# Turning the first norm's input by products with the diagonal of its row factors

## The chip, the cores and the metric

One Trainium2 chip, of which the kernel uses one core. The metric is the device time in microseconds of one execution of the whole program, read as the median of several runs. Five engines take part: TensorE (PE), ScalarE (ACT), VectorE (DVE), GpSimd (POOL) and SyncE (SP, which only issues DMAs here). They meet by semaphores alone.

## What is computed

One step of a two-layer decoder for 256 prompt tokens and 8 sample tokens of width 1024. Layer 0 is sparse attention, layer 1 a gated recurrence; each is followed by a gated feed-forward part, and each sub-layer has an RMS norm ahead of it. Only the first norm and the first projection matter here:

```python
def rmsnorm(x, g):
    xf = x.astype(jnp.float32)
    y = xf * lax.rsqrt(jnp.mean(xf * xf, axis=-1, keepdims=True) + RMS_EPS) * g.astype(jnp.float32)
    return y.astype(x.dtype)
...
    ap = rmsnorm(hp, norm_mix[i])
    asm = rmsnorm(hs, norm_mix[i])
...
    q, k, v, qi, ki, wi = jnp.split(a @ w_in, ATTN_SPLITS, axis=-1)
```

## The kernel before

**Layout.** Everything after the head is feature-major: a chunk is 128 features by 264 tokens (256 prompt tokens, then 8 samples), and there are eight chunks (`DC`). The input x arrives token-major, as two parts of 128 prompt tokens by 1024 (`xtok[:, 0]` and `xtok[:, 1]`) and one of 8 samples (`xsmp`), so it has to be turned. A product of f32 accuracy is made of three f16 products: activations are split into `aH` and `aL`, weights into `w_hi` and `w_lo`, and high x high, high x low and low x high are summed in PSUM.

**Units.** The work is a fixed list of units, each a block of 128 output columns of a weight. Unit u goes through SP (`load`, into one of four stage buffers), ACT (`hi(u)`: f16 high part, L593), DVE (`lo(u)`: f16 low part, L997), PE (24 products), and then ACT, DVE and POOL, which read the result out. A stage buffer is free again when the low part is made, so the loads follow DVE. Every engine has its own program written out in order, with waits on counts of semaphores; an instruction that waits holds up all behind it on its engine. Unit 2 is narrower (68 columns).

**The head.** SP issues x part 0 and part 1 (L474, L475), weights 0 to 2, the rope tables for the indexer (L478), weight 3, the other tables and further weights. ACT's queue issues the constants with the identity (L622), the samples (L623) and three small transfers of the page table and block numbers (L624 to L628), and then loads its table. POOL issues the norm weights as rows (L1949), sets `ones` (L1954), and waits for the page table to work out row numbers and gather index keys (L1957, L1959); after that it sets masks and small page sums.

The norm itself, in order:
- ACT squares the samples and x part 0 and sums them (L633, L635); DVE squares and sums x part 1 (L1019). One root over all three columns follows on ACT (L638), one reciprocal on DVE (L1022).
- ACT scales x part 0 by its row factors (L640), DVE scales part 1 and the samples (L1024, L1025). ACT then makes the high part of weight 0 (`hi(0)`, L641) and DVE its low part (`lo(0)`, L1026).
- PE runs 14 warming products of `ones` with itself (L1577), turns the norm weights (L1580), x part 1 (L1583), x part 0 (L1586) and the samples (L1591) by transposes, runs four more warming products, and waits until the samples' part of `aL` is made (`xs_split`).
- ACT reads the turned x out of PSUM times the norm weight into `aH` (L647 for chunks of prompt tokens, L651 for the samples of all chunks), DVE makes `aL` of the same chunks (L1033, L1037). Behind them come `hi` and `lo` of weights 1 to 3.
- PE makes unit 0 chunk by chunk (`chunk`, L1726 to L1728). Its first product waits for the low part of weight 0:

```python
                if c == 0:
                    pe.wait_ge(lo_done, place_in_line(u) + 1)
```

Unit 1 (`unit_low_last`, L1551 to L1555) takes its low part last; from unit 2 on `unit` (L1535 to L1541) is used.

**Later use of the factors.** At step 16 ACT makes the diagonals of the row factors, `rdiag`, by scaling the identity (L790, three instructions); at step 18 PE multiplies `ones` by them (L1806, L1807), which spreads the factors over all partitions (`r0T`). POOL's `scales` uses `r0T`, and also waits for `r0tok_done`. The raw x is not scaled elsewhere: `hT`, the residual, is kept scaled by the row factor and corrected by `eps0` and `r0z`.

**Counts of semaphores.** `rms_root` counts the roots of all norms, the first included, so whoever waits for a later norm's root waits for a number that includes those of the first. `x_turned` counts pairs of turned chunks.

Of the kernel before, what the change touches and what calls it, by code (L numbers as in the profile page):

```python
# [24 lines left out]
P = 128  # L25
# [62 lines left out]
WARM = 14  # L88
# [94 lines left out]
def build(nc, a, o):  # L183
    with ExitStack() as ctx:
# [23 lines left out]
        ss = sb("ss", [P, 3])  # L208
        rms = sb("rms", [P, 3])
# [164 lines left out]
        xn0, xn1, s_turned, x_turned = sem("xn0"), sem("xn1"), sem("s_turned"), sem("x_turned")  # L374
# [71 lines left out]
        def _(sp):  # L446
# [29 lines left out]
            for u in range(3):  # L476
                load_in(u)
            sp.dma_start(ca[:, CA_COSI:CA_W], a["const_a"][:, CA_COSI:CA_W]).then_inc(rope_i_in, 16)  # L478
# [101 lines left out]
        def _(act):  # L580
# [36 lines left out]
            def norm_root(k):  # L617
# [6 lines left out]
            act.dma_start(ptc[:], a["page_table"].rearrange("s g -> (s g)").unsqueeze(1).to_broadcast([2 * NS, 8]),  # L624
                          allow_slow_non_contiguous=True).then_inc(pages_in, 16)
            act.dma_start(blkc[:], a["const_a"][0:8, CA_IOTA:CA_IOTA + 1].unsqueeze(0).to_broadcast([2 * NS, 8, 1]),
                          allow_slow_non_contiguous=True).then_inc(pages_in, 16)
            act.dma_start(pt8[:], a["page_table"]).then_inc(pt_in, 16)  # L628
# [12 lines left out]
            hi(0)  # L641
# [87 lines left out]
            for u in range(LAST_STEP + 1):  # L729
# [258 lines left out]
        def _(dve):  # L988
# [20 lines left out]
            def norm_inverse(k):  # L1009
                dve.wait_ge(rms_root, k + 1)  # L1010
# [4 lines left out]
            v.tensor_reduce(lane[:], ident.rearrange("p (s r) -> p r s", s=NS), AX.X, ALU.add)  # L1015
            v.tensor_reduce(own[:], ident.rearrange("p (s r) -> p s r", s=NS), AX.X, ALU.add)
            dve.wait_ge(ones_set, 1)
            dve.wait_ge(x_in[1], 16)
            v.tensor_tensor_reduce(scratch[:, 2048:3072], xtok[:, 1, :], xtok[:, 1, :], 1.0, 0.0, ALU.mult, ALU.add,  # L1019
                                   ss[:, 1:2]).then_inc(ss_dve, 1)  # L1020
            dve.wait_ge(rms_root, 1)
            v.reciprocal(r0tok[:], rms[:]).then_inc(r0tok_done, 1)  # L1022
            dve.wait_ge(r0tok_done, 1)
# [1148 lines left out]
```

## Time and profile before

| | us |
|---|---|
| median of 3 runs | 592.01 |
| lowest and highest | 591.72, 592.43 |
| the profiled execution | 592.18 |
| its span, first to last instruction | 590.4 |

The profile is of one execution. A span is the time from the first to the last instruction of the program on the chip; the execution's own time has some 1.8 us around it. The engines' busy times in it are PE 579.4 us (98%), DVE 453.6 (77%), ACT 369.7 (63%), POOL 226.8 (38%). Matmuls overlap and their ends are modelled, so a PE that is busy all the time can still have small gaps between the starts of its products. In all rows below, times are in microseconds from the start of the span.

### The profile page before, as it was taken

The page shows a single profiled execution, that of the slowest core. Times are in us where ns is not written, and L with a number is a line of the kernel's source. Part 1 is how long each engine was busy: PE and PEld are TensorE (multiplying, and loading weights), DVE is VectorE, ACT ScalarE, POOL GpSimd, SP SyncE. Part 2 cuts the span into 40 slices and gives each one's busy share as a digit, 9 for nine tenths or more (in the row PEclk, how much of TensorE's full clock was granted, in tenths as well). Part 3 has the DMA queues.
Part 4 walks back from the last instruction along what each step waited for, and adds up shares of the span by engine and source line. Part 5 has one row for each costly group of instructions (what it writes and reads, how often), then busy time and mean ns, then how long its engine had stood idle before and what let it go on. Part 6 is the DMA issues. An engine that isn't in the chain of part 4 may idle for free.

```text
span 590.4 us, 12747 instructions
## 1 busy us (share of the span) xinstructions
PE 579.4 (98%) x5015; PEld 502.8 (85%) x5015; DVE 453.6 (77%) x904; ACT 369.7 (63%) x629; POOL 226.8 (38%) x230
## 2 busy tenths in 40 slices
PE   7999999999999999999999999999999999999995
PEld 7888889888888888888888888888888888888885
DVE  4899996666897778787778898789878777885542
ACT  6985566676765666575555788856756566654322
POOL 4241466713354544551000112273644555432220
PEclk9999999999999999999999999999999999999998
DMA  9959694329766766678997952065766666879602
GB/s 264 263 137 278 184 339 133 108 80 324 209 200 194 198 195 195 197 226 244 259 264 216 239 170 73 1 179 172 207 193 199 192 195 199 233 220 240 175 7 74
DMA packets 205420, 113.28 MB, mean 192 GB/s; under 512 B 5561, under 2 KB 202217, under 8 KB 205337
## 3 DMA queue, kind: packets, MB, share of 16 engines
q1 hardware_dynamic: 203169, 106.33, 63.9%
q0 software_dynamic: 1680, 5.79, 2.8%
q8 instruction: 40, 0.66, 0.5%
q10 hardware_dynamic: 512, 0.35, 0.2%
q14 instruction: 19, 0.16, 0.1%
HBM read 108.83 MB, written 3.86 MB: 191 GB/s over the span
## 4 chain that ended last, share of the span: by engine, by line
PE 92%; DVE 3%; POOL 1%; ACT 1%; issue 1%; DVEq 0%; ACTq 0%; POOLq 0%
PE acc L1538 25%; PE acc L1535 25%; PE acc L1541 25%; PE acc L1506 2%; PE acc L1726 1%; PE acc L1728 1%; PE acc L1727 1%; PE misc L1897 1%; PE acc L1561 1%; DVE w_lo L997 1%; PE misc L1663 1%; POOL hT L1930 1%; ACT w_hi L593 1%; PE misc L1642 1%; PE misc L1626 1%
## 5 line engine op out<-in xcount | busy, mean ns | idle before, releaser
L1535 PE MATMUL acc<-aH,w_hi 128*128 128x264 f16 (+1 forms) x886 | 244.5, 276 | 0.8 <-DVE work L1310 0.7
L1538 PE MATMUL acc<-aL,w_hi 128*128 128x264 f16 (+1 forms) x886 | 244.5, 276 | 0.0
L1541 PE MATMUL acc<-aH,w_lo 128*128 128x264 f16 (+1 forms) x886 | 244.5, 276 | 0.0
L997 DVE SCALAR_TENSOR_TENSOR w_lo<-stage,w_hi 128x1024 f16<-128x1024 f32 (+1 forms) x155 | 205.7, 1332 | 30.4 <-ACT w_hi L593 29.9
L593 ACT ACTIVATE w_hi<-stage 128x1024 f16<-128x1024 f32 (+1 forms) x155 | 171.1, 1109 | 32.4 <-PE acc L1541 25.2
L1535 PE MATMUL acc<-zH,w_hi 128*128 128x264 f16 x384 | 106.0, 276 | 0.0
L1538 PE MATMUL acc<-zL,w_hi 128*128 128x264 f16 x384 | 106.0, 276 | 0.0
L1541 PE MATMUL acc<-zH,w_lo 128*128 128x264 f16 x384 | 106.0, 276 | 0.0
L1538 PEld LDWEIGHTS acc<-aL,w_hi 128*128 128x128 f16 (+1 forms) x886 | 88.1, 99 | 13.5
L1535 PEld LDWEIGHTS acc<-aH,w_hi 128*128 128x128 f16 (+1 forms) x886 | 86.8, 98 | 14.5 <-issue 1.5
L1541 PEld LDWEIGHTS acc<-aH,w_lo 128*128 128x128 f16 (+1 forms) x886 | 88.1, 99 | 12.6
L2016 POOL TENSOR_TENSOR scratch<-work,r0z 128x264 f32<-128x264 f32 x44 | 65.5, 1488 | 75.2 <-ACT work L891 75.2
L2014 POOL COPY ftail<-scratch 128x10 f32<-128x10 f32 x44 | 49.1, 1116 | 35.3 <-DVE scratch L1328 35.0
L885 ACT ACTIVATE work<-scratch,fprm 128x264 f32<-128x264 f32 x44 | 26.7, 608 | 48.8 <-DVE scratch L1328 48.6
L1328 DVE TENSOR_TENSOR scratch<-acc,rinv 128x264 f32<-128x264 f32 x44 | 19.0, 432 | 39.3 <-PE acc L1541 39.2
L1535 PEld LDWEIGHTS acc<-zH,w_hi 128*128 128x128 f16 x384 | 37.6, 98 | 5.6
L1541 PEld LDWEIGHTS acc<-zH,w_lo 128*128 128x128 f16 x384 | 37.6, 98 | 5.6
L1538 PEld LDWEIGHTS acc<-zL,w_hi 128*128 128x128 f16 x384 | 37.6, 98 | 5.6
L891 ACT ACTIVATE work<-work 128x264 f32<-128x264 f32 x44 | 18.6, 423 | 35.0 <-DVE work L1341 35.0
L1946 POOL TENSOR_TENSOR sqsum<-sqsum,sq 128x264 f32<-128x264 f32 x18 | 16.0, 886 | 54.6 <-ACT sq L615 54.0
L607 ACT ACTIVATE aH<-hT,gcol 128x264 f16<-128x264 f32 x24 | 12.3, 514 | 32.7 <-DVE hT L1361 18.2
L2046 POOL TENSOR_TENSOR area<-area,scratch 128x264 f32<-128x264 f32 x16 | 17.6, 1102 | 31.4 <-DVE area L1081 31.4
(421 smaller groups left out, 951.7 us busy)
## 6 DMA issues: line engine op xcount, KB each, us to landing
stage<-in_w_ffn_up SPq DMA_DIRECT2D x88, 512.0 KB, 4.7
stage<-in_w_ffn_down SPq DMA_DIRECT2D x32, 704.0 KB, 5.7
stage<-in_w_attn_in SPq DMA_DIRECT2D x22, 512.0 KB, 6.6
stage<-in_w_rec_in SPq DMA_DIRECT2D x16, 512.0 KB, 4.9
stage<-in_w_attn_out SPq DMA_DIRECT2D x8, 512.0 KB, 3.8
stage<-in_w_rec_out SPq DMA_DIRECT2D x8, 512.0 KB, 3.8
area<-in_w_attn_in SPq DMA_DIRECT2D x4, 512.0 KB, 4.6
area<-in_x_prompt SPq DMA_DIRECT2D x2, 512.0 KB, 4.6
```

Source lines behind the costliest of these rows:

```text
L593: nc.scalar.activation(halves_of(u)[0], stage[:, s, 0:n, 0:cols], ACT.Copy, scale=WSCALE).then_inc(hi_done, 1)
L885: nc.scalar.activation(c32[:, p, :], gs[:, p, :], ACT.Identity, scale=fprm[layer][:, FROW_W + 2, j:j + 1], bias=fprm[layer][:, FROW_B, j:j ...
L891: nc.scalar.activation(c32[:, p, :], c32[:, p, :], ACT.Gelu_apprx_tanh).then_inc(gelu_done, 1)
L997: v.scalar_tensor_tensor(low, stage[:, place_in_line(u) % 4, 0:n, 0:cols], WSCALE, high, ALU.mult, ALU.subtract).then_inc(lo_done, 1)
L1328: v.tensor_tensor(gs[:, p, :], acc[:, u % 4, 0:T], rinv[:], ALU.mult).then_inc(acc_read, 1)
L1535: t_.matmul(out, high[:, c, :], xH[:, x0 + c, :], start=first and c == 0, stop=False)
L1538: t_.matmul(out, high[:, c, :], xL[:, x0 + c, :], start=False, stop=False)
L1541: ins = t_.matmul(out, low[:, c, :], xH[:, x0 + c, :], start=False, stop=last and c == n - 1)
L1946: g.tensor_tensor(sqsum[:], sqsum[:], sq[:, c % 2, :], ALU.add).then_inc(ss_done, 1)
L2014: g.tensor_copy(ftail[:, :, j], gs[:, p, TP - 2:T]).then_inc(tail_copied, 1)
L2016: g.tensor_tensor(gr[:, p, :], c32[:, p, :], r0z[:], ALU.mult).then_inc(gr_done, 1)
L2046: g.tensor_tensor(dst, dst, rot[0:part, (before(u) + 1) % 2, :], ALU.subtract).then_inc(roped, 1)
```

## The change

Each of the three parts of x gets its own root. In place of scaling the rows of x and transposing the result, PE multiplies the raw part (as the stationary operand) by the diagonal matrix of its row factors, which turns and scales at once.

- ACT's queue issues two DMAs in place of five; the three small ones go to SP, behind weights 0 to 2 and ahead of the rope tables and weight 3.
- ACT squares x part 0 and takes its root at once, squares one half of part 1's columns, takes the samples' root, and then part 1's, whose other half DVE has summed (`ss_half`, given to the root as its bias). DVE also squares the samples.
- DVE makes each reciprocal and each diagonal `rdiag` (`row_factor`), so that the three diagonals are there from the head on and ACT's three at step 16 go.
- PE runs 8 warming products in place of 14, then turns part 0, the norm weights, the samples and part 1, in this order, by f32 matmuls.
- `hi(0)` moves behind chunks 0 and 1 and the samples of `aH` on ACT; `lo(0)` moves to the same place on DVE. The samples' high part comes after chunk 1 and not after chunk 3.
- DVE's reductions `lane` and `own` move behind `lo(3)`. Waits on counts are renumbered.

```diff
-WARM = 14
+WARM = 8
...
             sp.dma_start(xtok[:, 1, :], a["x_prompt"][0, P:TP, :]).then_inc(x_in[1], 16)
             for u in range(3):
                 load_in(u)
+            sp.dma_start(ptc[:], a["page_table"].rearrange("s g -> (s g)").unsqueeze(1).to_broadcast([2 * NS, 8]),
...
+            sp.dma_start(pt8[:], a["page_table"]).then_inc(pt_in, 16)
             sp.dma_start(ca[:, CA_COSI:CA_W], a["const_a"][:, CA_COSI:CA_W]).then_inc(rope_i_in, 16)
...
             nc.scalar.preload_act_table(ACT.Sqrt)
             act.wait_ge(ones_set, 1)
-            act.wait_ge(xs_in, 16)
-            nc.scalar.activation(scratch[0:NS, 1024:2048], xsmp, ACT.Square, accum_out=ss[0:NS, 2:3]).then_inc(ss_act, 1)
             act.wait_ge(x_in[0], 16)
-            nc.scalar.activation(scratch[:, 0:1024], xtok[:, 0, :], ACT.Square, accum_out=ss[:, 0:1]).then_inc(ss_act, 1)
+            nc.scalar.activation(scratch[:, 0:D], xtok[:, 0, :], ACT.Square, accum_out=ss[:, 0:1]).then_inc(ss_act, 1)
+            act.wait_ge(ss_act, 1)
+            nc.scalar.activation(rms[:, 0:1], ss[:, 0:1], ACT.Sqrt, bias=epsc[:, 0:1], scale=1.0 / D).then_inc(rms_root, 1)
+            act.wait_ge(x_in[1], 16)
+            nc.scalar.activation(scratch[:, D:D + D // 2], xtok[:, 1, D // 2:D], ACT.Square, accum_out=ss[:, 1:2]).then_inc(ss_act, 1)
+            act.wait_ge(ss_dve, 1)
+            nc.scalar.activation(rms[0:NS, 2:3], ss[0:NS, 2:3], ACT.Sqrt, bias=epsc[0:NS, 0:1], scale=1.0 / D).then_inc(rms_root, 1)
             act.wait_ge(ss_act, 2)
-            act.wait_ge(ss_dve, 1)
-            nc.scalar.activation(rms[:], ss[:], ACT.Sqrt, bias=epsc[:, 0:1], scale=1.0 / D).then_inc(rms_root, 1)
-            act.wait_ge(r0tok_done, 1)
-            nc.scalar.activation(xtok[:, 0, :], xtok[:, 0, :], ACT.Copy, scale=r0tok[:, 0:1]).then_inc(xn0, 1)
-            hi(0)
+            act.wait_ge(ss_dve, 2)
+            nc.scalar.activation(rms[:, 1:2], ss[:, 1:2], ACT.Sqrt, bias=ss_half[:, 0:1], scale=1.0 / D).then_inc(rms_root, 1)
...
-                if c == 3:
+                if c == 1:
                     act.wait_ge(xg_done, 1)
                     nc.scalar.activation(aH[:, :, TP:T], xg[:], ACT.Copy).then_inc(xs_split, 1)
+                    hi(0)
...
-                if u == 16:
-                    act.wait_ge(const_in, 16)
-                    for t in range(3):
-                        ins = nc.scalar.activation(rdiag[:, t, :], ident, ACT.Copy, scale=r0tok[:, t:t + 1])
-                    ins.then_inc(rdiag_done, 1)
...
+            dve.wait_ge(ones_set, 1)
+            dve.wait_ge(xs_in, 16)
+            v.tensor_tensor_reduce(scratch[0:NS, 2048:3072], xsmp, xsmp, 1.0, 0.0, ALU.mult, ALU.add,
+                                   ss[0:NS, 2:3]).then_inc(ss_dve, 1)
+
+            def row_factor(n, rows_, t):
+
+                dve.wait_ge(rms_root, n)
+                v.reciprocal(r0tok[rows_, t:t + 1], rms[rows_, t:t + 1]).then_inc(r0tok_done, 1)
+                dve.wait_ge(r0tok_done, n)
+                v.tensor_scalar(rdiag[rows_, t, rows_], ident[rows_, rows_], r0tok[rows_, t:t + 1], None, ALU.mult).then_inc(rdiag_done, 1)
+
             dve.wait_ge(const_in, 16)
...
+            row_factor(1, slice(0, P), 0)
             dve.wait_ge(x_in[1], 16)
...
+            row_factor(2, slice(0, NS), 2)
+            row_factor(3, slice(0, P), 1)
             dve.wait_ge(s_turned, 2)
...
                 if c == 1:
                     dve.wait_ge(xs_split, 1)
                     v.tensor_tensor(aL[:, :, TP:T], xg[:], aH[:, :, TP:T], ALU.subtract).then_inc(xs_split, 1)
+                    lo(0)
...
-            pe.wait_ge(const_in, 16)
+            def turn_x(t):
+
+                pe.wait_ge(rdiag_done, 1 if t == 0 else 3)
+                for c in range(DC):
+                    ins = t_.matmul(misc[:, c // 2, c % 2 * TP + t * P:c % 2 * TP + t * P + P], xtok[:, t, c * P:(c + 1) * P],
+                                    rdiag[:, t, :], start=True, stop=True)
+                    if t and c % 2:
+                        ins.then_inc(x_turned, 1)
+
+            turn_x(0)
             pe.wait_ge(nrm_in, 16 * 3)
             t_.transpose(acc[:, 1, 0:5 * DC], nrow, ident[0:5 * DC, 0:5 * DC]).then_inc(s_turned, 1)
-            pe.wait_ge(xn1, 1)
+            pe.wait_ge(rdiag_done, 2)
             for c in range(DC):
...
+                ins = t_.matmul(acc[:, 3, NS * c:NS * (c + 1)], xsmp[:, c * P:(c + 1) * P], rdiag[0:NS, 2, 0:NS], start=True, stop=True)
             ins.then_inc(s_turned, 1)
+            turn_x(1)
```

## Rows read from the trace of the kernel before

**Rows 1.** The page's chain of work that ended last, by engine.
```profile
PE 92%; DVE 3%; POOL 1%; ACT 1%; issue 1%; DVEq 0%; ACTq 0%; POOLq 0%
```

**Rows 2.** Four stretches: length, busy PE, weight loads, DVE, ACT, POOL; clock, DMA share, GB/s.
```profile
3.40:8.90 5.50, 5.50 (x26) 5.50 (x26) 2.60 (x6) 4.40 (x7) 0.52 (x2) 1.00 0.99 296
13.35:25.00 11.65, 11.65 (x104) 10.39 (x105) 9.50 (x15) 11.42 (x24) 1.49 (x2) 1.00 1.01 284
25.00:85.00 60.00, 60.00 (x487) 51.02 (x486) 56.94 (x181) 39.74 (x94) 25.06 (x25) 1.00 0.80 234
85.00:580.00 495.00, 493.61 (x4329) 428.32 (x4327) 377.83 (x686) 308.30 (x494) 193.78 (x180) 1.00 0.65 185
```

**Rows 3.** Timeline of PE in the head: start, duration, engine, line, operation, tiles, count.
```profile
3.40 6.05 PE L1561 MATMUL acc<-ones 128*128 128x128 f32 x28 [3.40 <-POOL ones L1954]
...
9.38 0.25 PE L1580 MATMUL acc<-ca,area 40*128 40x40 f32 x1
...
9.56 1.09 PE L1583 MATMUL misc<-ca,area 128*128 128x128 f32 x8
...
11.46 0.66 PE L1591 MATMUL acc<-ca,area 8*128 8x8 f32 x8
...
13.35 0.29 PE L1726 MATMUL acc<-aH,w_hi 128*128 128x264 f16 x1
```

**Rows 4.** The same timeline, ACT and DVE.
```profile
4.01 1.28 ACT L630 ACT_TABLE_LOAD   x1 [4.01 <-issue]
...
6.36 1.04 ACT L635 ACTIVATE scratch<-area 128x1024 f32<-128x1024 f32 x1
6.40 1.23 DVE L1019 CUSTOM_DVE_ANT_0 scratch<-area 128x1024 f32<-128x1024 f32 x1 [0.73 <-DMA area<-in_x_prompt]
...
7.30 0.18 ACT L635 ACTIVATION_READ_ACCUMULATOR scratch<-area 128x1 f32 x1
...
7.73 0.30 ACT L638 ACTIVATE rms<-ss,epsc 128x3 f32<-128x3 f32 x1 [0.24 <-DVE ss L1019]
8.05 0.18 DVE L1022 RECIPROCAL r0tok<-rms 128x3 f32<-128x3 f32 x1 [0.42 <-ACT rms L638]
...
9.32 1.04 ACT L593 ACTIVATE w_hi<-stage 128x1024 f16<-128x1024 f32 x1
...
10.39 1.23 DVE L997 SCALAR_TENSOR_TENSOR w_lo<-stage,w_hi 128x1024 f16<-128x1024 f32 x1 [0.70 <-ACT w_hi L593]
...
10.97 1.57 ACT L647 ACTIVATE aH<-misc,gcol 128x256 f16<-128x256 f32 x4 [0.53 <-PE misc L1586]
...
12.29 0.87 DVE L1033 SCALAR_TENSOR_TENSOR aL<-misc,gcol,aH 128x256 f16<-128x256 f32 x2
...
12.41 0.27 ACT L651 ACTIVATE aH<-xg 128x64 f16<-128x64 f32 x1
...
12.57 1.57 ACT L647 ACTIVATE aH<-misc,gcol 128x256 f16<-128x256 f32 x4
```

**Rows 5.** Timelines near 79 and 92 us: f32 products of PE and their weight loads.
```profile
79.18 0.61 PE L1806 MATMUL misc<-trow,ones 128*128 128x128 f32 x4
...
91.70 0.30 PEld L1713 LDWEIGHTS misc<-seld,ones 8*128 8x128 f32 x2
```

**Rows 6.** L790; L474 and L452 (issue near 9.1) with their landings; POOL's longest wait.
```profile
L790 ACT ACTIVATE trow<-ca,r0tok x3: 392/396/401, 71.1 to 71.6; 128x128 f32<-128x128 f32 x3
...
L474 SPq DMA_DIRECT2D area<-in_x_prompt x1: 392/392/392, 0.7 to 0.7; - x1
...
DMA to landing us min/median/max: 4.2/4.2/4.2
...
L452 SPq DMA_DIRECT2D stage<-in_w_attn_in x1: 435/435/435, 9.1 to 9.1; - x1
...
DMA to landing us min/median/max: 5.4/5.4/5.4
...
POOL zH L2046 <- DVE zH L1081: 11.8, 3, 8.1
```

More of the change, by code:

```diff
@@ L208, in build @@
         ss = sb("ss", [P, 3])
+        ss_half = sb("ss_half", [P, 1])
         rms = sb("rms", [P, 3])
@@ L373, in build @@
         ss_act, ss_dve, r0tok_done = sem("ss_act"), sem("ss_dve"), sem("r0tok_done")
-        xn0, xn1, s_turned, x_turned = sem("xn0"), sem("xn1"), sem("s_turned"), sem("x_turned")
+        s_turned, x_turned = sem("s_turned"), sem("x_turned")
         xg_done, xs_split, x_kept = sem("xg_done"), sem("xs_split"), sem("x_kept")
@@ L477, in _ @@
                 load_in(u)
+            sp.dma_start(ptc[:], a["page_table"].rearrange("s g -> (s g)").unsqueeze(1).to_broadcast([2 * NS, 8]),
+                          allow_slow_non_contiguous=True).then_inc(pages_in, 16)
+            sp.dma_start(blkc[:], a["const_a"][0:8, CA_IOTA:CA_IOTA + 1].unsqueeze(0).to_broadcast([2 * NS, 8, 1]),
+                          allow_slow_non_contiguous=True).then_inc(pages_in, 16)
+            sp.dma_start(pt8[:], a["page_table"]).then_inc(pt_in, 16)
             sp.dma_start(ca[:, CA_COSI:CA_W], a["const_a"][:, CA_COSI:CA_W]).then_inc(rope_i_in, 16)
@@ L1009, in norm_inverse @@
             def norm_inverse(k):
-                dve.wait_ge(rms_root, k + 1)
+                dve.wait_ge(rms_root, k + 3)
                 v.reciprocal(rinv[:], root[:]).then_inc(rinv_done, 1)
                 dve.wait_ge(rinv_done, k)
+            dve.wait_ge(ones_set, 1)
[7 more added lines that the diff above has]
+                v.tensor_scalar(rdiag[rows_, t, rows_], ident[rows_, rows_], r0tok[rows_, t:t + 1], None, ALU.mult).then_inc(rdiag_done, 1)
             dve.wait_ge(const_in, 16)
-            v.tensor_reduce(lane[:], ident.rearrange("p (s r) -> p r s", s=NS), AX.X, ALU.add)
-            v.tensor_reduce(own[:], ident.rearrange("p (s r) -> p s r", s=NS), AX.X, ALU.add)
-            dve.wait_ge(ones_set, 1)
+            row_factor(1, slice(0, P), 0)
             dve.wait_ge(x_in[1], 16)
[L1019 to L1023, printed above, removed]
-            v.tensor_scalar(xtok[:, 1, :], xtok[:, 1, :], r0tok[:, 1:2], None, ALU.mult).then_inc(xn1, 1)
-            v.tensor_scalar(xsmp, xsmp, r0tok[0:NS, 2:3], None, ALU.mult).then_inc(xn1, 1)
-            lo(0)
+            v.tensor_tensor_reduce(scratch[:, 3072:3072 + D // 2], xtok[:, 1, 0:D // 2], xtok[:, 1, 0:D // 2], 1.0 / D, EPS,
+                                   ALU.mult, ALU.add, ss_half[:, 0:1]).then_inc(ss_dve, 1)
+            row_factor(2, slice(0, NS), 2)
+            row_factor(3, slice(0, P), 1)
             dve.wait_ge(s_turned, 2)
@@ L1037, in _ @@
                     v.tensor_tensor(aL[:, :, TP:T], xg[:], aH[:, :, TP:T], ALU.subtract).then_inc(xs_split, 1)
+                    lo(0)
             for u in (1, 2, 3):
                 lo(u)
+            v.tensor_reduce(lane[:], ident.rearrange("p (s r) -> p r s", s=NS), AX.X, ALU.add)
+            v.tensor_reduce(own[:], ident.rearrange("p (s r) -> p s r", s=NS), AX.X, ALU.add)
             def gate_params():
@@ L1577, in _ @@
             keep_warm(acc[:, 0, 0:P], WARM)
-            pe.wait_ge(const_in, 16)
+            def turn_x(t):
[6 more added lines that the diff above has]
+            turn_x(0)
             pe.wait_ge(nrm_in, 16 * 3)
             t_.transpose(acc[:, 1, 0:5 * DC], nrow, ident[0:5 * DC, 0:5 * DC]).then_inc(s_turned, 1)
-            pe.wait_ge(xn1, 1)
+            pe.wait_ge(rdiag_done, 2)
             for c in range(DC):
-                t_.transpose(misc[:, c // 2, c % 2 * TP + P:c % 2 * TP + TP], xtok[:, 1, c * P:(c + 1) * P], ident)
-            pe.wait_ge(xn0, 1)
-            for c in range(DC):
-                ins = t_.transpose(misc[:, c // 2, c % 2 * TP:c % 2 * TP + P], xtok[:, 0, c * P:(c + 1) * P], ident)
-                if c % 2:
-                    ins.then_inc(x_turned, 1)
-            pe.wait_ge(xn1, 2)
-            for c in range(DC):
-                ins = t_.transpose(acc[:, 3, NS * c:NS * (c + 1)], xsmp[:, c * P:(c + 1) * P], ident[0:NS, 0:NS])
+                ins = t_.matmul(acc[:, 3, NS * c:NS * (c + 1)], xsmp[:, c * P:(c + 1) * P], rdiag[0:NS, 2, 0:NS], start=True, stop=True)
             ins.then_inc(s_turned, 1)
+            turn_x(1)
             def lows(h):
@@ L1803, in _ @@
                     pe.wait_ge(act_kept, DC + 4)
-                    pe.wait_ge(rdiag_done, 1)
+                    pe.wait_ge(rdiag_done, 3)
                     for t in range(2):
@@ L1892, in _ @@
                         pe.wait_ge(tail_kept, 1)
-                        pe.wait_ge(rms_root, 3)
+                        pe.wait_ge(rms_root, 5)
                     if n >= 2:
@@ L1908, in _ @@
             ffn(1)
-            pe.wait_ge(rms_root, 4)
+            pe.wait_ge(rms_root, 6)
             pe.wait_ge(tail_kept, 2)
@@ L1976, in scales @@
             def scales():
-                pool.wait_ge(r0tok_done, 1)
+                pool.wait_ge(r0tok_done, 3)
                 pool.wait_ge(r0_kept, 1)
```

5 lines of the change are left out of this document (removed).

## The prediction, made before the result was known

> **What bounds the kernel now.** I read the chain of waits first: TensorE (PE) holds 92% of it [rows 1]. Then the busy time in stretches: from 25 to 580 us PE waits 1.4 us in all, and its queue is dense from the first product of weight 0 at 13.35 on [rows 2]. Before that product stands a chain that nothing hides. So the end moves with the start of the first product, as long as ScalarE (ACT) and VectorE (DVE), busy 11.42 and 9.50 of the 11.65 us behind it, and DVE 56.94 of the next 60 [rows 2], are shifted by no more than PE. The change is read there.
>
> PE's head [rows 3]: from 3.40 on 14 warming products, 28 passes, which end when the norm weights are turned at 9.38; x part 1 from 9.56 and part 0 behind it, 16 transposes at 0.11 us; the samples from 11.46, eight at 0.06; then DVE's low parts let the first product start at 13.35. The first 26 passes take 5.50 us, 0.212 each [rows 2], and the same 128x128 f32 pass takes 0.112 later [rows 5]. The granted clock reads 1.00 in that stretch [rows 2], but the pace is that of the two levels 1.2 and 2.4 GHz, so I count half speed until about 8.9.
>
> **Where x part 0 can start.** It lands at 0.7 + 4.2 = 4.9 [rows 6]. ACT's table load ended at 5.29 [rows 4] and now stands ahead of three DMA issues, so I take 5.0. The square and its read end 1.12 later (6.36 to 7.48), the root takes 0.30, the reciprocal 0.18 [rows 4]: about 6.7 with the steps between. The sample square that DVE now does costs 1.23 [rows 4] and ends near 6.5, beside ACT's. The 128x128 product of identity and factor isn't in the trace; it lies between 0.18 (the reciprocal) and 0.40 (ACT's same work, L790) [rows 4, 6]; I take 0.2, as DVE's reciprocal is the nearer row. PE starts part 0 at 7.0. The eight warming products left end at 3.40 + 16 x 0.213 = 6.8, so PE waits 0.2 there and the cut of WARM costs nothing; what it could cost is the clock (first rival). If the table load gained nothing, all this is 0.3 later, and as those passes run at half speed it costs 0.15.
>
> **What the turning costs.** A transpose is one pass (eight records for eight, L1583 [rows 3]). A f32 product is two (four records for two, L1806, 0.112 apart; two loads for one with 8 rows, L1713, 0.11 apart even with 8 columns [rows 5]). So each part of x is 16 passes, and so are the samples.
> - Part 0: from 7.0 nine passes until 8.9, seven at 0.112: 9.7.
> - The norm weights as now, 0.18: 9.9.
> - Samples: 16 x 0.112 = 1.8, so 11.7. They were 0.58. The row factors of the samples and of part 1 are ready: even if DVE's half square costs the whole 1.23, they come by 6.9 + 1.23 + 2 x 0.4 = 8.9.
> - Part 1: chunk 1 is whole after four passes, 11.7 + 0.34 to start the last, 0.27 until it ends, 0.1 to ACT: 12.4. Before, ACT began at 10.97 [rows 4].
>
> All passes together are 48 where 24 were, and the scalings of x that they replace ended when PE's warming did (ACT's lies between the reciprocal at 8.05 and weight 0's high part at 9.32 [rows 4]): little of that is given back.
>
> The Trainium skill says, under Transposes in Perfetto Trace Analysis, that a logical transpose should be a transpose and no ordinary matmul, and in the Terms of TensorE: Matmul & The Clock Gate that transpose mode is four times as fast for FP32. The trace shows a factor of two (0.22 to 0.11) for 128 columns. By four the time would be the third rival's.
>
> **Weight 0.** Its high part (ACT) and low part (DVE) were made at 9.32 and 10.39 while ACT waited for PE [rows 4]. Now the high part stands behind chunks 0 and 1 and the samples' high part: 12.4 + 2 x 0.36 + 0.16 = 13.3, and 1.04 long: 14.35. DVE's low part needs it and takes 1.23: 15.6. DVE is free by then: its two chunks and the samples take 0.87 and some 0.2 from 13.3. PE's first product of weight 0 waits for the low part (`lo_done`): 15.65, against 13.35. The move alone puts 2.27 on the path; what hid it was ACT's idle time, and that now comes earlier, from about 8.5 to 12.4, and is not used. **The head is 2.3 us later.**
>
> **What follows it.** DVE makes chunks 2 to 7 from 15.55 at 0.39 each, the last ready at 17.95 where PE wants it at 15.65 + 7 x 0.34 = 18.0: no wait. ACT's chunks 2 to 7 and weights 1 to 3 start 2.3 late, as PE does. DVE gets the two reductions for lane and own behind weight 3, about 0.6; it idles there now until the first rotation, so they are hidden, and at worst push that by 0.6. Three DMAs move from ACT's queue to SP's, ahead of the rope tables and weight 3. An issue like that of L452 is 0.43 [rows 6], so 1.3, at double 2.6. Weight 3 lands now at 9.1 + 5.4 = 14.5 [rows 6] and is not wanted by ACT before 17.5: hidden. POOL gets its page numbers some 5 us later, and with them the gather of the index keys, the masks and the small page sums behind it; it waits 8.1 us for the first rotation now [rows 6]: hidden. Its `scales` and PE's factor product at step 18 wait for counts reached long before. ACT loses three 0.40 us scalings at 71 us, no gain, as PE doesn't wait there. The renumbered waits on `rms_root` name the same roots.
>
> **Sum.** The profiled execution took 592.18 for a span of 590.4. 592.18 + 2.3 = 594.5; it stands 0.17 over the median, so 594.4. About 0.2% (1.2 us) can be told from no change.
>
> **The rivals.**
> - *The clock rises later.* Nothing in the trace tells how PE's short waits at 7.0, or the phase of the run, move the rise. The same holds the other way: if it rises just as part 0 starts, nine passes save 0.1 each, the head is only 1.3 to 1.4 later, and 593.5 follows; I count that into the forecast. If none of the 27 passes after 8.9 that lie ahead of chunk 1 got full speed, the head would be 27 x 0.1 = 2.7 later still: 597.2. Halfway, 595.8, is this rival's time. For it: the warming gets shorter. Against: PE stays busy from 3.4 to past 13. The TensorE page, Part 1, says that the slow clock is the idle state and activity releases it; by that rule the trace's rise after 5.5 us of work should come back.
> - *No change.* The product with a diagonal is one pass. Part 0 ends at 8.7, the samples at 9.6, ACT starts at 10.1, the high part ends at 12.1, the low part at 13.35: the first product at 13.4, as now, 592.2. It decides at one point, how many records eight products of L1583's kind have; L1806 and L1713 speak against it [rows 5]. A like result, 593, needs the shift to be taken up by the 1.4 us that PE waits later [rows 2].
> - *A product costs four transposes*, 0.44, and 0.24 for the samples. Part 0 ends at 11.45, the samples at 13.55, ACT starts at 14.7, the first product comes at 17.95: 4.6 later, 596.8. The rows of L1806 exclude nearly all of it. It is what the Trainium skill's factor of four (Terms, above) would make of this kernel.
> - Faster by more than 1.2 us needs the first product before 12.2, so ACT's chunk 0 before 9.0, in the middle of part 0's passes. I see no mechanism and leave it a remainder.
>
> **Numbers.** Forecast, head 1.3 to 2.6 later: 0.75. Later clock: 0.10. Four transposes: 0.02. No change: 0.09. Remainder: 0.04, faster. So slower 0.87, same 0.09, faster 0.04. The range reaches from 593.3 (early clock, all else as forecast) to 596.2 (the later clock's middle, with 0.4 for the diagonal's cost, DVE's extra 0.6 and the table load); what lies beyond is the 0.13 of the last two cases and a part of the late clock's.
>
> **What would show it.** In the changed profile: part 0's first pass near 7.0, 16 records a part; the passes change from 0.21 to 0.11 near 8.9; samples 1.8 us; ACT's chunk 0 near 12.4; weight 0's high part 13.3 to 14.35; the low part until 15.6, named as the one that ends PE's wait before the first product; the first product near 15.65; from there on the same lengths as now, with no new wait of PE. I am wrong if the first product comes before 14.5, if half speed lasts past 10, or if PE's waits after 20 us grow or shrink by over 0.5.

## The result, and the profile after

| | before | after |
|---|---|---|
| median of six runs, us | 592.15 | 595.07 |
| lowest and highest | 591.72, 592.68 | 594.78, 596.01 |
| the profiled execution | 592.18 | 595.05 |
| its span | 590.4 | 593.2 |

The ratio is 1.0053, with a 95% interval of 1.0040 to 1.0066: the change costs 2.9 us. Between the two profiled executions it is 2.87 us, of which the head holds 2.09.

**The head.** First the timeline of PE after the change (start, duration, engine, line, operation, tiles, count; in brackets the idle time ahead and what ended it):

```profile
3.40 3.53 PE L1567 MATMUL acc<-ones 128*128 128x128 f32 x16 [3.40 <-POOL ones L1962]
7.26 2.05 PE L1588 MATMUL misc<-trow,area 128*128 128x128 f32 x16 [0.32 <-DVE trow L1021]
9.24 0.25 PE L1595 MATMUL acc<-ca,area 40*128 40x40 f32 x1
9.42 1.95 PE L1598 MATMUL acc<-trow,area 8*128 8x8 f32 x16
11.30 2.05 PE L1588 MATMUL misc<-trow,area 128*128 128x128 f32 x16
13.19 1.06 PE L1567 MATMUL acc<-ones 128*128 128x128 f32 x8
15.44 0.27 PE L1734 MATMUL acc<-aH,w_hi 128*128 128x264 f16 x1 [1.20 <-DVE w_lo L994]
```

Each part of x is 16 passes where it was eight [rows 3], and so are the samples: from 9.42 to the next row's start at 11.30 they take 1.88 us, against 0.58 (from 11.46 to 12.04, where PE's warming goes on). The last row is the first product of weight 0, at 15.44 against 13.35, and what ended the wait before it is the low part of weight 0. The same stretch on ACT and DVE:

```profile
5.14 1.06 ACT L633 ACTIVATE scratch<-area 128x1024 f32<-128x1024 f32 x1 [2.07 <-DMA area<-in_x_prompt]
6.32 0.29 ACT L635 ACTIVATE rms<-ss,epsc 128x1 f32<-128x1 f32 x1
...
12.11 0.84 ACT L648 ACTIVATE aH<-misc,gcol 128x256 f16<-128x256 f32 x2 [2.39 <-PE misc L1588]
12.84 0.25 ACT L652 ACTIVATE aH<-xg 128x64 f16<-128x64 f32 x1
12.98 1.05 ACT L599 ACTIVATE w_hi<-stage 128x1024 f16<-128x1024 f32 x1
13.93 2.29 ACT L648 ACTIVATE aH<-misc,gcol 128x256 f16<-128x256 f32 x6
16.07 2.59 ACT L599 ACTIVATE w_hi<-stage 128x1024 f16<-128x1024 f32 x3
```

```profile
6.72 0.16 DVE L1019 RECIPROCAL r0tok<-rms 128x1 f32<-128x1 f32 x1 [0.29 <-ACT rms L635]
6.92 0.29 DVE L1021 TENSOR_SCALAR trow<-ca,r0tok 128x128 f32<-128x128 f32 x1
...
14.07 1.22 DVE L994 SCALAR_TENSOR_TENSOR w_lo<-stage,w_hi 128x1024 f16<-128x1024 f32 x1
```

The diagonal is ready at 7.21. ACT then idles 2.39 us before chunk 0 (12.11, before 10.97 [rows 4]); weight 0's high part, which stood at 9.32 in such an idle stretch, now stands at 12.98, after the work that PE is waiting for.

**Behind the head.** These are the stretches of [rows 2] from the first product on, each shifted by 2.09 (columns as there):

```profile
15.44:27.09 11.65, 11.65 (x104) 10.48 (x105) 9.91 (x17) 11.42 (x24) 2.62 (x8) 1.00 0.89 244
27.09:87.09 60.00, 60.00 (x487) 51.01 (x486) 56.99 (x181) 38.83 (x91) 25.07 (x25) 1.00 0.83 232
87.09:582.09 495.00, 493.27 (x4325) 427.89 (x4322) 378.55 (x686) 307.89 (x494) 192.51 (x180) 1.00 0.65 185
```

The first two are the same to the record: 104 and 487 products, ACT 11.42 us busy. The third holds four products fewer in the same length, so something more was lost behind 87 us. The weight loads' list of waits (wait, total, times, longest) names it:

```profile
PEld misc L1720 <- DVE zL L1258: 0.6, 1, 0.6
```

It is at 93.88 and the list of before has no such row. Two things delay DVE there. The first is a weight that ACT waits for (timeline of ACT, then the landings of all weights of L453):

```profile
89.49 1.06 ACT L599 ACTIVATE w_hi<-stage 128x1024 f16<-128x1024 f32 x1 [0.79 <-DMA stage<-in_w_attn_in]
```

```profile
L453 SPq DMA_DIRECT2D stage<-in_w_attn_in x23: 367/432/3123, 1.6 to 86.4; - x23
...
DMA to landing us min/median/max: 3.6/4.7/11.2
```

The longest landing is 11.2 us, where it is 9.0 in the profile of before. The second is an instruction of DVE that took 0.69 us where it took 0.21 in before (timelines of DVE, before and after):

```profile
89.68 0.21 DVE L1251 TENSOR_TENSOR md<-cb,smx 8x64 f32<-8x64 f32 x1
```

```profile
92.54 0.69 DVE L1257 TENSOR_TENSOR md<-cb,smx 8x64 f32<-8x64 f32 x1
```

It took 0.21 in every other profile of this case too; why not here isn't known. The instruction behind it, the `zL` that PE's wait ends with, starts at 93.16 and at 89.82 before: 1.25 more than the head's shift, of which 0.48 are the slow instruction's. Before, that `zL` was done 1.0 ahead of PE's product, so the late weight alone, some 0.8, would by this estimate not have stopped PE. PE's queue is 2.58 later behind this place (the output transpose of L1839 at 535.92 is L1847 at 538.50). The rest is at the very end, in the last row of SP's timeline, before and after:

```profile
587.57 0.34 SPq L471 DMA_DIRECT2D out_y_sample<-area  x1
```

```profile
590.16 0.52 SPq L472 DMA_DIRECT2D out_y_sample<-area  x1
```

It starts 2.59 later and takes 0.18 longer to issue; the span ends 2.8 later. So of 2.87 us 2.09 lie in the head, 0.49 near 92 us and 0.28 behind the last products. These are the parts of one execution; the experiments show that they differ in others whose sum is the same.

### The profile page after: what moved, and what is told of

Its sections match the earlier page's. It is cut to its first block, busy times and chain, and to the rows that moved or that the text cites. A ratio compares the mean times of both kernels' runs of the same rounds, so it can differ in the third digit from the quotient of the medians.

```text
span 593.2 us, 12774 instructions
## 1 busy us (share of the span) xinstructions
PE 580.3 (98%) x5027; PEld 503.6 (85%) x5027; DVE 454.5 (77%) x909; ACT 367.4 (62%) x627; POOL 226.1 (38%) x230
## 4 chain that ended last, share of the span: by engine, by line
PE 88%; DVE 4%; DMA 3%; ACT 2%; POOL 1%; issue 1%; DVEq 0%; ACTq 0%
PE acc L1544 24%; PE acc L1541 24%; PE acc L1547 24%; PE acc L1512 2%; DMA stage<-in_w_attn_in 2%; DVE w_lo L994 2%; PE acc L1734 1%; PE acc L1736 1%; PE acc L1735 1%; PE misc L1905 1%; ACT w_hi L599 1%; DMA area<-in_x_prompt 1%; PE misc L1671 1%; POOL hT L1938 1%; PE misc L1650 1%
## 5 line engine op out<-in xcount | busy, mean ns | idle before, releaser
L613 ACT ACTIVATE aH<-hT,gcol 128x264 f16<-128x264 f32 x24 | 12.3, 514 | 32.1 <-DVE hT L1367 17.6
```

## The experiments

Three places are followed in every kernel: the first product of weight 0, ACT's chunk 0, and the index products (L1681 before, L1689 after), the first work of PE behind weight 3's products that needs something ACT reads out. Times are of the profiled execution, in us, medians over all runs. Before a semicolon stands the place, behind it the shift against before.

| kernel | first product | chunk 0 | index products | median | ratio (95%) |
|---|---|---|---|---|---|
| before | 13.35 | 10.97 | 28.13 | 592.15 | |
| after | 15.44; 2.09 | 12.11; 1.14 | 30.22; 2.09 | 595.07 | 1.0053 (1.0040 to 1.0066) |
| e1_weight0_early | 14.00; 0.65 | 12.02; 1.05 | 29.20; 1.07 | 593.58 | 1.0032 (1.0020 to 1.0044) |
| e2_weight0_late_alone | 14.70; 1.35 | 10.65; -0.32 | 31.08; 2.95 | 593.86 | 1.0034 (1.0021 to 1.0047) |
| e3_samples_transposed | 14.03; 0.68 | 10.70; -0.27 | 28.80; 0.67 | 593.86 | 1.0033 (1.0020 to 1.0046) |
| e4_early_and_transposed | 12.68; -0.67 | 10.71; -0.26 | 27.86; -0.27 | 593.12 | 1.0021 (1.0012 to 1.0030) |
| e5_transfers_back | 15.90; 2.55 | 12.57; 1.60 | 30.69; 2.56 | 595.16 | 1.0055 (1.0042 to 1.0068) |
| e7_pe_kept_busy | 15.84; 2.49 | 12.51; 1.54 | 30.61; 2.48 | 595.12 | 1.0060 (1.0045 to 1.0075) |
| e8_only_high_early | 15.31; 1.96 | 12.15; 1.18 | 30.03; 1.90 | 595.52 | 1.0052 (1.0039 to 1.0065) |
| e9_act_filler | 14.45; 1.10 | 12.47; 1.50 | 30.58; 2.45 | 594.94 | 1.0043 (1.0030 to 1.0056) |
| e6_before_warm12 | 13.13; -0.22 | 10.75; -0.22 | 27.92; -0.21 | 591.97 | 0.9998 (0.9989 to 1.0007) |
| e10_no_warming | 19.59; 6.24 | 16.25; 5.28 | 34.36; 6.23 | 596.96 | 1.0083 (1.0069 to 1.0096) |
| e11_high_early_kept_busy | 16.13; 2.78 | 12.83; 1.86 | 30.85; 2.72 | 595.15 | 1.0057 (1.0043 to 1.0071) |
| e12_samples_last | 13.33; -0.02 | 10.26; -0.71 | 28.10; -0.03 | 593.35 | 1.0021 (1.0012 to 1.0030) |

The places also move from execution to execution. In the profiles of the kernels built on the changed one, x part 0 lands between 4.2 us (e1, e3, e4) and 4.7 us (e9) after its issue, 4.3 in after, and ACT's square of it starts between 5.01 and 5.50. With the first warming, part 0's passes take 2.05 us in most of them, but 2.16 in e7, 2.34 in e5 and 2.58 in e11. So e11 has chunk 0 0.68 later than e8, with the same work ahead of it. A difference of a few tenths between two kernels in this table needn't come from the edit; comparisons of places within one execution are safer.

**One half at a time.** The first four take the change's two costs apart.

e1 is the changed kernel with both parts of weight 0 made behind the last root and the last diagonal:

```diff
+            hi(0)
             act.wait_ge(s_turned, 1)
...
-                    hi(0)
...
             row_factor(3, slice(0, P), 1)
+            lo(0)
...
-                    lo(0)
```

> The changed kernel with weight 0's high and low part put back ahead of the wait for the turned x (the high part behind the third root, the low part behind the third diagonal); all else stays. If weight 0's place is a term of its own on PE's path, the first product comes when DVE has made two chunks and the samples' low part, which the changed kernel's trace has at 13.99: at 14.05 in place of 15.44, and the time falls by 1.4 to 593.7. Rival, the turning alone sets the head and weight 0 only fills a gap: the first product stays within 0.3 of 15.4 and the time near 595. A second rival, what the end does isn't tied to the first product: the product comes at 14.05 and the time stays.

e2 is the kernel before with weight 0's parts, and the samples' high part, where the change puts them:

```diff
-            hi(0)
             act.wait_ge(s_turned, 1)
...
-                if c == 3:
+                if c == 1:
                     act.wait_ge(xg_done, 1)
                     nc.scalar.activation(aH[:, :, TP:T], xg[:], ACT.Copy).then_inc(xs_split, 1)
+                    hi(0)
...
-            lo(0)
             dve.wait_ge(s_turned, 2)
...
+                    lo(0)
```

> The kernel before with only weight 0's split moved behind chunks 0 and 1 and the samples' high part, as the change has it; the turning is as before. If the place costs by itself: the samples' high part starts at 12.4, weight 0's high part at 12.6, ends at 13.6, the low part at 14.85, the first product at 14.9 in place of 13.35, and the time is 592.15 + 1.55 = 593.7. Rival, the place is only dear beside the late turning: the first product within 0.3 of 13.35 and 592.2.

e3 is the changed kernel with the samples scaled by DVE and transposed:

```diff
             row_factor(2, slice(0, NS), 2)
+            v.tensor_scalar(xsmp, xsmp, r0tok[0:NS, 2:3], None, ALU.mult).then_inc(xs_scaled, 1)
...
-            pe.wait_ge(rdiag_done, 2)
+            pe.wait_ge(xs_scaled, 1)
             for c in range(DC):
-                ins = t_.matmul(acc[:, 3, NS * c:NS * (c + 1)], xsmp[:, c * P:(c + 1) * P], rdiag[0:NS, 2, 0:NS], start=True, stop=True)
+                ins = t_.transpose(acc[:, 3, NS * c:NS * (c + 1)], xsmp[:, c * P:(c + 1) * P], ident[0:NS, 0:NS])
```

> The changed kernel, but the samples are scaled by DVE (one instruction of 0.76) and turned by eight transposes as before; the two prompt parts stay products with the diagonal. If a product costs two passes and the samples' passes are bound by their weight loads (16 at 0.11), this takes 1.25 off the path: the first product at 14.2 and 593.8. Rival, the samples' passes are nearly free or their turning is hidden: 15.2 or later and 594.9 or more.

e4 has the edits of e1 and e3 together.

> Both together: weight 0 early and the samples by transposes. ACT's chunk 0 starts at 10.8, DVE's low part of weight 0 ends at 11.6, two chunks and the samples' low part follow until 12.6, the first product at 12.65, which is 0.7 before that of the kernel before. If the end follows the first product one to one, the time is 2.8 under the changed kernel's, 592.3, or 591.5 counted from the kernel before; the 0.5 that the changed kernel loses near 92 us decides between the two. Rival, the two parts hide each other: less than 2.2 in sum, 592.9 or more.

As expected, moving weight 0 back (e1) gives 1.49 us of the 2.92. In the profiles 1.02 of this stand at the index products, and the rest is the 0.49 near 92 us, which e1 doesn't lose. Moving weight 0 late in the kernel before, and nothing else (e2), makes the first product 1.35 later and costs 1.7 to 1.8 in the median. Transposing the samples (e3) gives 1.21, as eight passes of 0.07 take the place of 16 of 0.12. Both together (e4) give 1.95, less than the sum, and the kernel is still 1.0 slower than before although its first product comes 0.67 earlier. Here e4 missed what was expected, and the rival, less than 2.2 in sum, came. Its trace shows where the 0.67 goes. In the waits of PE stands a new row:

```profile
PE misc L1691 <- issue: 0.4, 1, 0.4
```

and ACT's timeline in e4 has no idle time between chunk 0 and the read-out for these products:

```profile
23.62 0.37 ACT L706 COPY scratch<-acc 32x264 f32<-32x264 f32 x1
24.00 0.37 ACT L707 COPY scratch<-acc 32x264 f32<-32x264 f32 x1
24.39 1.06 ACT L600 ACTIVATE w_hi<-stage 128x1024 f16<-128x1024 f32 x1
25.47 0.37 ACT L735 COPY zH<-acc 4x264 f32<-4x264 f32 x1
```

The same copy (L732 before) starts at 25.75 in the kernel before, 0.28 later, and that is the shift of the index products. They start 2.38 to 2.40 behind this copy in before, after, e1, e4 and e9; in e8, where PE is the later one, 3.10 behind it. So two queues bound the stretch behind the head: PE's, shifted with the first product, and ACT's, shifted with chunk 0 and, where the high part of weight 0 stands behind chunk 1, by 0.94 more (from chunk 0 to chunk 2 ACT takes 1.82 in after, 0.88 in e1). The larger of the two shifts is that of the index products in every row of the table but e2's, within 0.06: after 1.14 + 0.94 = 2.08 and 2.09; e1 1.05 and 0.65; e3 0.67 and 0.68; e5 2.54 and 2.55; e10 6.22 and 6.24. In after the two are equal, which is why the forecast's rule, that the end moves with the first product, held there.

This accounts for e4's profiled execution, 592.50 or 0.32 over before's: 0.27 earlier at the index products, 0.30 lost between them and the output transposes, and 0.28 at the end. That execution is the fastest of e4's ten. The other 0.6 up to the median of 593.12 is not explained.

**Which of the two binds.** e9 gives ACT of e1 one more copy of a weight's length behind chunk 1, to a place that nobody reads; e8 moves only the high part back and leaves the low part late. e9, beside the edits of e1:

```diff
                     nc.scalar.activation(aH[:, :, TP:T], xg[:], ACT.Copy).then_inc(xs_split, 1)
+                    nc.scalar.activation(scratch[:, 3584:4096].bitcast(F16), xtok[:, 0, :], ACT.Copy, scale=WSCALE)
```

> The kernel with weight 0 early (593.6) with one more copy of 128x1024 on ACT, of x part 0 to an unused place, where the changed kernel has the high part of weight 0. Its result isn't used. The first product stays at 13.96, as PE and DVE have what they need. If ACT's queue binds behind the head, the index products come at 30.15 in place of 29.2 and the time is 594.5. Rival, the first product sets the end: 593.6 as without it.

e8, on the changed kernel:

```diff
+            hi(0)
             act.wait_ge(s_turned, 1)
...
-                    hi(0)
```

> The changed kernel with only ACT's high part of weight 0 back in its old place; DVE's low part stays behind chunks 0 and 1. DVE's low part then starts at 13.9 and the first product comes at 15.2, only 0.2 earlier, while all that ACT does behind chunk 1 comes 0.95 earlier. If the low part on PE's path binds (as I forecast), the time falls by 0.2 only, to 594.9. If ACT's queue from chunk 0 on is what binds (the index products at step 5 moved with ACT's chunk in all four kernels so far, not with the first product), those products come at 29.3 to 29.8 in place of 30.2 and the time falls by 0.5 to 0.9, to 594.2 to 594.6.

In e9 PE's first product is 1.10 late and the index products 2.45, which is ACT's 1.50 + 0.94; DVE has no more work than in e1. Once PE has begun it waits for a chunk's low part, in the list of its waits:

```profile
PE acc L1735 <- DVE aL L1038: 0.4, 1, 0.4
```

This shows ACT's queue as the bound. The index products came later than expected, since part 0 landed and started later in that execution (at 7.62, in e1 at 7.13). In e8 ACT is 1.18 late and the low part still ends PE's wait, at 15.31: the index products follow PE. Of the two cases expected there, the one bound by PE came in the places, but neither in the time. The profiled execution took 594.39 and not 594.9, as it loses nothing near 92 us, and the median, 595.52, is one of the three runs with a low clock (below). At the index products the high part alone gives 0.19 and both halves (e1) 1.02, so it takes both in ACT's and DVE's idle time to gain much.

**Another order of the samples.** e12 is e4 with part 1 turned before the samples, whose high part comes after chunk 3 again.

> Weight 0 early and the samples transposed (593.1), and in addition part 1 of x is turned ahead of the samples and ACT makes the samples' high part behind chunk 3 and not behind chunk 1. ACT's chunk 0 starts at 10.1 to 10.5 in place of 10.7, but waits for the samples' product before its fifth chunk, which gives back some of it; the first product comes at 12.7. If the later of both paths counts, the index products come at 27.6 to 27.8 in place of 27.86 and the time is 592.6 to 593.0; it would have to be under 591.9 to beat the kernel before. Rival, the stall for the samples costs more than the order gives: 593.1 or more.

Chunk 0 comes at 10.26, the earliest of all, but the first product waits for the samples' low part (13.33), the index products stand at 28.10 and not at 27.6 to 27.8, and the median, 593.35, is no better than e4's: the rival that the stall costs what the order gains held.

**The transfers.** e5 puts the three small DMAs back on ACT's queue, ahead of the table load.

```diff
-            sp.dma_start(ptc[:], a["page_table"].rearrange("s g -> (s g)").unsqueeze(1).to_broadcast([2 * NS, 8]),
...
-            sp.dma_start(pt8[:], a["page_table"]).then_inc(pt_in, 16)
...
+            act.dma_start(ptc[:], a["page_table"].rearrange("s g -> (s g)").unsqueeze(1).to_broadcast([2 * NS, 8]),
...
+            act.dma_start(pt8[:], a["page_table"]).then_inc(pt_in, 16)
             nc.scalar.preload_act_table(ACT.Sqrt)
```

> The changed kernel with only the three small transfers (page table, block numbers) back on ACT's queue ahead of its table load. The changed kernel loses 0.5 us near 92 us, where ACT waits for a weight that landed 11.2 us after its issue, and 0.28 in its last 8 us, where the last store is issued and lands later; every kernel with the transfers on SP's queue has the 0.28, and those built on the kernel before don't. If the move to SP's queue is what does both, the head costs up to 0.2 more (x part 0's square at 5.3 in place of 5.14), the last stretch from PE's first transposes for the output to the end is 54.46 again in place of 54.75, and the time is 594.3 to 594.7. Rival, both are independent of the queue: 54.75 and 595.1 to 595.3.

The 0.28 at the end stays, so the moved transfers are not its cause: that theory fell. The first product is 0.46 later, but this is no price of the order. The square of part 0 begins at 5.31 and not at 5.14, behind a table load that ends at 5.26 and behind x, which lands 4.5 us after its issue and not 4.3. The other 0.29 is in part 0's passes, which take 2.34 and not 2.05, the first of them being at half pace. e7, which keeps after's order, has the first product at 15.84, only 0.06 earlier than e5's.

Near 92 us nothing is lost, neither in e5 nor in e7. Their heads are 2.55 and 2.49 late and after's is 2.09, yet the three profiled executions took 595.03, 594.97 and 595.05. So of the change's 2.9 us the 0.28 at the end is there each time, and what the head holds lies between 2.1 and 2.6 in these three.

**The clock.** I had taken the runs of after near 596 (596.01 and 595.79, whose mean granted clock is 0.993 and 0.994, the others 0.996 or 0.997) for ones in which PE's idle time before the first product let the clock fall. The profiled execution of e2 is such a run and shows it. Its windows (columns as in [rows 2]) and its products:

```profile
12.80:14.65 1.85, 0.09 (x1) 0.00 (x0) 1.50 (x4) 1.85 (x6) 0.45 (x2) 1.00 1.12 370
14.70:16.00 1.30, 1.30 (x9) 0.97 (x10) 1.30 (x4) 1.30 (x4) 0.00 (x0) 0.68 0.80 249
16.00:18.70 2.70, 2.70 (x14) 1.91 (x13) 2.70 (x6) 2.70 (x6) 0.00 (x0) 0.52 0.77 218
18.70:21.00 2.30, 2.30 (x23) 1.99 (x22) 1.11 (x1) 2.25 (x6) 0.00 (x0) 1.00 0.62 154
```

```profile
14.70 0.27 PE L1726 MATMUL acc<-aH,w_hi 128*128 128x264 f16 x1 [1.81 <-DVE w_lo L997]
14.81 0.27 PE L1727 MATMUL acc<-aL,w_hi 128*128 128x264 f16 x1
...
17.10 0.43 PE L1727 MATMUL acc<-aL,w_hi 128*128 128x264 f16 x1
17.32 0.43 PE L1728 MATMUL acc<-aH,w_lo 128*128 128x264 f16 x1
...
18.73 0.28 PE L1726 MATMUL acc<-aH,w_hi 128*128 128x264 f16 x1
18.84 0.28 PE L1727 MATMUL acc<-aL,w_hi 128*128 128x264 f16 x1
```

PE idles 1.8 us, starts at full pace (the expectation of e7, below, has the idle time and the place of the fall wrong), and from 15.2 to 18.5 the granted clock is about half (2.4 to 1.2 GHz): starts 0.22 apart and not 0.11. The 15 products there cost 15 x 0.11 = 1.6 us, and 1.35 + 1.6 = 2.95 is e2's shift of the index products, the one that the two queues did not explain. Two of e2's five runs are near 595.1 and three near 593.8, 1.3 apart. To test it, e7 fills the idle time of the changed kernel with ten warming products in place of four, and e11 that of e8 with nine.

```diff
-            keep_warm(acc[:, 2, 0:P], 4)
+            keep_warm(acc[:, 2, 0:P], 10)
```

> The changed kernel with ten warming products in place of four between the turning and the first product, so that PE is busy until about 15.4 and not only until 14. Two of six runs of the changed kernel took 595.8 to 596.0 at a lower mean granted clock (0.993 to 0.994 against 0.996), and the kernel with weight 0 late alone shows PE's passes at 0.22 in place of 0.11 from its first product on, after 0.8 us of idleness. If the idle time before the first product lets the clock fall in some runs, all runs here lie within 594.7 to 595.3 with a clock of 0.996 or more, and none above 595.5. Rival, the phase of the clock's rise at the start does it: about a third of the runs near 595.9 as before.

> The kernel with only the high part of weight 0 early (three of its five runs took 595.5 to 595.7 at a clock of 0.993, two 594.4) with nine warming products in place of four between the turning and the first product. If PE's 1.2 us of idleness there lets the clock fall, as the trace of the kernel with weight 0 late alone shows, no run here has a clock of 0.994 or less, and the median is 594.4 to 594.7. Rival, the idle time isn't the cause: again half of the runs at 0.993 and 595.5.

None of their 11 runs has a clock of 0.994 or less, as expected. The times missed. e7 has two runs at 0.995 with 596.95 and 597.38, e11 one with 596.6. e7's median, 595.12, is after's; e11's, 595.15, is 0.37 under e8's, but 594.4 to 594.7 was expected. In e11 the added warming also reaches up to the first product, which comes 3.30 behind chunk 0 where it is 3.16 in e8. Over all kernels with warming, the clock was 0.994 or less in 8 of 26 runs of the kernels in whose profile PE idles 1.0 to 1.8 us just before its first product (after, e2, e3, e5, e8) and in 1 of 54 of those where it does not (e1, e4, e6, e7, e9, e11, e12), and in none of the 47 runs of before beside them. After and e8 had 5 such runs in 11 and the same two kernels kept busy none in 11, which speaks for the idle time as the cause; e3, which idles 1.2 us and had none in five, and e1, which had one without idling, show that it decides nothing alone. What makes the runs at 0.995 near 597 is open, as none was the profiled one.

e6 and e10 change the first warming: 12 for 14 in the kernel before, and none in the changed one.

> The kernel before with 12 warming products in place of 14, nothing else. In its trace the warming ends at 9.4 while DVE's scaling of x part 1 is done at 9.0, and ACT's chunk 0 waits for PE until 10.97, with ACT free from 10.44. If the head counts through the later of ACT's chunk 0 and the first product, chunk 0 starts at 10.5 and the first product at 12.9, and the time falls by 0.4 to 591.75. Rival, the shorter warming lets the clock rise later or the start is bound by x: 592.1 or more.

> The changed kernel without any warming product ahead of x part 0. PE's first work is then part 0 at 7.2. If the clock rises only some 3 to 5.5 us after PE's work begins (3.1 to 5.5 us in the traces so far), the turning runs at 0.213 a pass until 10.3 to 12.7: the first product comes 1.6 to 2.8 later than the changed kernel's 15.44 and the time is 596.7 to 597.9. Rival, the clock's rise doesn't depend on the warming (it comes at 6.5 to 8.9 by itself): less than 1 later, 595.1 to 596.1.

e6 moved the head by 0.22 in its profile and the median by 0.17, about half of what was expected, with a ratio whose interval holds 1: no difference that can be told. In e10 every turning pass is at half pace (timeline of PE):

```profile
7.49 3.76 PE L1588 MATMUL misc<-trow,area 128*128 128x128 f32 x16 [7.49 <-DVE trow L1021]
11.18 0.33 PE L1595 MATMUL acc<-ca,area 40*128 40x40 f32 x1
11.43 3.58 PE L1598 MATMUL acc<-trow,area 8*128 8x8 f32 x16
14.94 3.78 PE L1588 MATMUL misc<-trow,area 128*128 128x128 f32 x16
18.51 1.24 PE L1567 MATMUL acc<-ones 128*128 128x128 f32 x8
```

The warming is worth 596.96 - 595.07 = 1.9 us in the median and 3.7 between the two profiled executions. The profiled one, at 598.72, is the slowest of e10's five; the others lie between 596.68 and 597.04. The median is in the range expected, but in the one trace the half pace lasts until about 18.8 and not until 10.3 to 12.7. The other runs are 1.7 to 2.0 us shorter, so their half pace probably ended earlier, which no trace shows.

## Why the prediction was right, and where it was off

The forecast, 594.4 in a range of 593.3 to 596.2, and its direction held; the median was 0.7 above it. That the head came out near, 2.09 for 2.3, is partly luck: the pace doubled earlier than forecast and saved 0.9, and several small steps took 0.7 back. Behind the head the forecast had nothing, and 0.77 was lost there in the profiled execution. By its own steps:

- **A product is two passes, for part 0, part 1 and the samples.** Right: 16 records each. The rivals of one pass (no change) and of four (596.8) are out. The Trainium skill's factor of four for FP32 (TensorE: Matmul & The Clock Gate, Terms) is two in this kernel: 16 passes in 2.05 us against eight in 1.09. For the samples it is 1.88 to 0.58, over three; their transposes took 0.07 each, not the 0.06 of the forecast.
- **Part 0 starts at 7.0.** It was 7.26. The table load is off the path: the square starts 0.09 behind the landing of x, and what the other order costs can't be told: e5's 0.46 holds a later landing and slower passes, which e7 has with this order. The diagonal's product took 0.29, between the bounds of 0.18 and 0.40 but not at the end that I took.
- **Half pace until 8.9.** It ended near 6.4, so all of part 0 ran at 0.12 a pass and the norm weights came at 9.24, not at 9.7. The nine passes saved some 0.9, as the forecast's early case said. That case made the head 1.3 to 1.4 later; it was 0.7 more, from the late start (0.26), passes nearer 0.12 than 0.11 (0.18 on part 0, 0.06 on the samples), ACT's start on chunk 0 (0.11) and the steps behind it (0.1).
- **Weight 0's parts are put on the path**, high 13.3 to 14.35, low to 15.6, first product 15.65. Measured 12.98 to 14.03, 15.29 and 15.44, and the low part is what ended PE's wait. The size, "the move alone puts 2.27 on the path", needs a correction: e1 shows that without it PE would still be 0.65 and ACT 1.05 late. So the place of weight 0 is worth 1.44 at the first product and 1.02 at the index products; the 1.49 of the medians is more, as e1's profile has no loss near 92 us.
- **The end moves with the first product.** True of the measured kernel, incomplete as a rule. The condition in the forecast, ACT and DVE shifted by no more than PE, is an equality in after (2.08 and 2.09) and fails in e1, e4 and e9, where ACT decides.
- **No new wait after 20 us.** This step failed, if narrowly: 0.49 near 92 us. The forecast followed the moved transfers and the shift through the queues but not the weight transfers among POOL's gathers, one of which landed after 11.2 us; DVE's one slow instruction (0.48) came on top. It isn't a fixed cost: between the index products and the output transposes e3 and e4 lose 0.3 and e12 0.6, while e1, e5, e7, e8 and e9 lose nothing.
- **The moved transfers, the reductions and the three scalings are hidden.** Right as far as the rows go, though not in size: SP issues the three from 6.38 to 9.34, 3.0 us and not 1.3 to 2.6, but the rope tables behind them are issued faster than before, and weight 3 goes out only 0.7 later. It lands at 15.1 and ACT takes it up behind 17.6, and the stretches of 11.65 and 60 us above are unchanged.
- **Nothing at the end.** 0.28 was there, in all kernels built on the changed one and in neither built on the one before (e2, e6). It isn't the moved transfers' queue (e5). Its cause is open.
- **The clock rises later.** In after's profile it rose earlier, in those of e5, e7 and e11 only within part 0's passes. What the rival missed is a second fall, in the idle time that the change opened before the first product; it touches two of after's six runs and so not its median.

## What to carry to other kernels

Before work is moved out of an idle stretch of an engine, ask what that stretch was hiding: here a weight's split of 1.0 us on ACT and 1.2 us on DVE cost nothing while both waited for PE, and 1.0 us at the index products, 1.5 in the median, behind the work that PE waited for. Where two engines' queues are both dense, the end moves by the larger of their shifts, so follow each from its own first late instruction to the place where they meet next; shortening one alone (e4's first product, 0.67 early) gives only as much as the other allows. A scaling folded into an f32 product saves its own duration only if it was on the path, and pays for it with twice the passes of a transpose, which for the 8 samples was three times the time.

## What the runs showed of the hardware that was not expected

- The 8-row samples: a transpose of 8 x 128 took 0.07 a piece (0.58 for eight), a product of the same shape 2 x 0.12, as much as one of 128 rows. The product does not get cheaper with fewer rows here.
- The pace doubles at different times after the same start: from 3.40 on, at about 6.4 in after and at about 8.9 in before. The granted clock reads 1.00 on both sides of that rise, but 0.52 in e2's slow stretch; in the head only the distance between passes tells. For e10, whose PE is busy from 7.49 on, the stretch of half pace reaches to about 18.8 in the profile, and the row still reads 1.00:

```profile
16.00:18.00 2.00, 2.00 (x11) 2.00 (x11) 0.87 (x3) 1.75 (x4) 0.00 (x0) 1.00 0.11 43
...
19.00:20.00 1.00, 1.00 (x11) 0.96 (x11) 1.00 (x3) 1.00 (x4) 0.00 (x0) 1.00 0.00 0
```

Eleven records of PE fall into 2.0 us in the first of these windows and into 1.0 us in the second.
- One transfer of 512 KB among the first issued, x part 0, landed 4.2 to 4.7 us after its issue in the profiles of this case, and what waits for it moved with it.
